# Input x loaded by column blocks, and its transposes spread through the first group of products

### Which function is being tuned?

```python
def rms_norm(x, g):
    xf = x.astype(jnp.float32)
    y = xf * lax.rsqrt(jnp.mean(xf * xf, axis=-1, keepdims=True) + RMS_EPS)
    return (y * g.astype(jnp.float32)).astype(x.dtype)

def swiglu(h, w_in, w_out):
    gate, up = jnp.split(h @ w_in, 2, axis=-1)
    return (jax.nn.silu(gate) * up) @ w_out
...
D_MODEL, SEQ, D_FF = 1024, 512, 2816
x = x + 0.5 * swiglu(rms_norm(x, ffn_norm[0, 0]), ffn_w_in[0, 0], ffn_w_out[0, 0])   # the first block
```

### Which lines change?

`x` is loaded as four blocks of 256 columns (two x tiles each) in place of four blocks of 128 rows. The first weight chunk is issued ahead of all of them; x block 0 comes behind it, then the parameters, x block 1, weight chunk 1, x blocks 2 and 3, and the remaining chunks. TensorE turns only the tiles 0 and 1 at the start, then the parameters; the tiles 2 and 3, 4 and 5, 6 and 7 are turned inside the first group, each pair behind the products of the first k of the chunks j = 0, 1 and 2, and into the banks 4 to 7. VectorE handles the tiles of the first update in pairs: two copies out of the banks, two low parts, two sums of squares. The sum over the partitions that `rstd` needs is issued behind the first k of chunk 3 in the first group, where it was behind the first k of chunk 2. ScalarE runs a one-column copy ahead of everything else. The landing place of x gets its own name at another address.

```diff
--- before.py
+++ after.py
@@ -144,6 +144,8 @@
             wt_lo, wt_hi, gate, up, part = tensors(
                 c, wt_lo=((SLOTS, 3, 2, P), F32R), wt_hi=((SLOTS, 3, 2, P), F32R), gate=((2, T), F32), up=((2, T), F32),
                 part=((2, 2, HT), F32))
+        with ExitStack() as c:
+            (_, x_in_rows) = tensors(c, x_gap=((FT, T), F32), x_in_rows=((TB, D), F32))
         with ExitStack() as c:
             x_rows, par_rows = tensors(c, x_rows=((TB, D), F32), par_rows=((2, P), F32))
         with ExitStack() as c:
@@ -398,7 +400,7 @@
                 m = ph["order"][i]
                 if u == 0:
                     dve.wait_ge(x_turned, i + 1)
-                    dve.tensor_copy(x[:, m], bank[m][:, :]).then_inc(x_new, 1)
+                    dve.tensor_copy(x[:, m], bank[4 + m % 4][:, :]).then_inc(x_new, 1)
                     return
                 if i == KT - 1:
                     dve.wait_ge(w_used, ph["c0"])
@@ -424,6 +426,18 @@
                     return
                 dve.wait_ge(ssq_ready, KT * ph["ssq"] + i)
                 dve.tensor_tensor(ssq[:, :], ssq[:, :], square[:, i % 2], ALU.add).then_inc(ssq_ready, 1)
+
+            if u == 0:
+                for i in range(0, KT, 2):
+                    for m in (i, i + 1):
+                        new_x(m)
+                    if i == 0:
+                        dve.wait_ge(par_ready, 2)
+                    for m in (i, i + 1):
+                        low(m)
+                    for m in (i, i + 1):
+                        add_squares(m)
+                return
 
             first, ahead = (0, 4) if ph["order"] == IN_ORDER else (4, 2)
             if u is not None:
@@ -437,8 +451,6 @@
                     add_squares(first - 1)
                 for i in range(first, first + ahead):
                     new_x(i)
-                if u == 0:
-                    dve.wait_ge(par_ready, 2)
             for i in range(first, KT):
                 if p is not None:
                     low(i)
@@ -886,13 +898,17 @@
                         if first:
                             pe.wait_ge(xg_lo_ready, KT * ph["prep"] + place(ph, k) + 1)
                         for m in range(4):
-                            if first and k == 0:
+                            if first and k == 0 and c0 == 0:
+                                pe.wait_ge(par_ready, 2)
+                            elif first and k == 0:
                                 pe.wait_ge(x_new, KT * ph["x"] + place(ph, m) + 1)
                             if half == 1 and k == 0 and m == 3:
                                 pe.wait_ge(rstd_step, 2 * ph["rstd"] + 1)
                             last = products(pe, bank[4 * half + m][:, :], s, kk * 512 + m * P,
                                             xg_hi[:, k], xg_lo[:, k], k == 0, k == KT - 1)
-                        if first and ph["stat"] is not None and j == 2 and kk == 0:
+                        if first and c0 == 0 and kk == 0 and j < KT // 2 - 1:
+                            turn_x(pe, j + 1)
+                        if first and ph["stat"] is not None and j == (3 if c0 == 0 else 2) and kk == 0:
                             spread_squares_pe(pe, ph)
                     last.then_inc(w_used, 1)
 
@@ -979,9 +995,12 @@
 
 
         def start_load(sp, load_chunks):
-            for b in range(TB):
-                sp.dma_start(x_rows[:, b, :], x_in[0, b * P:(b + 1) * P, :]).then_inc(x_landed[b], 16)
+            def columns_of_x(i):
+                cols = slice(i * 2 * P, (i + 1) * 2 * P)
+                sp.dma_start(x_in_rows[:, :, cols], x_in[0].rearrange("(b p) n -> p b n", p=P)[:, :, cols]).then_inc(x_landed[i], 16)
+
             load_chunks(range(1))
+            columns_of_x(0)
             for first, n, v in PAR_LOADS:
                 sp.dma_start(par_rows[first % P:first % P + n * KT, first // P, :],
                              v.rearrange("(k p) -> k p", p=P)).then_inc(par_landed, 16)
@@ -989,7 +1008,11 @@
                 row = PAR_QK - P + i * NG
                 for half in range(2):
                     sp.dma_start(par_rows[row:row + NG, 1, half * HD:(half + 1) * HD], v).then_inc(par_landed, 16)
-            load_chunks(range(1, G_CHUNKS))
+            columns_of_x(1)
+            load_chunks(range(1, 2))
+            for i in range(2, KT // 2):
+                columns_of_x(i)
+            load_chunks(range(2, G_CHUNKS))
 
         def start_pool(pool):
             pool.memset(ident[:, :], 0.0).then_inc(id_zero, 1)
@@ -998,22 +1021,27 @@
                                pattern=[[-1, P]], channel_multiplier=1).then_inc(const_ready, 1)
             pool.memset(ones[:, :], 1.0).then_inc(const_ready, 1)
 
+        def turn_x(pe, i):
+            pe.wait_ge(x_landed[i], 16)
+            for m in (2 * i, 2 * i + 1):
+                if m >= 4:
+                    pe.wait_ge(x_new, m - 3)
+                for b in range(TB):
+                    last = pe.transpose(bank[4 + m % 4][:, b * P:(b + 1) * P], x_in_rows[:, b, m * P:(m + 1) * P], ident[:, :])
+                last.then_inc(x_turned, 1)
+
         def start_pe(pe):
             pe.wait_ge(const_ready, 2)
-            for m in range(KT):
-                for b in range(TB):
-                    if m == 0:
-                        pe.wait_ge(x_landed[b], 16)
-                    last = pe.transpose(bank[m][:, b * P:(b + 1) * P], x_rows[:, b, m * P:(m + 1) * P], ident[:, :])
-                last.then_inc(x_turned, 1)
+            turn_x(pe, 0)
             pe.wait_ge(par_landed, 16 * (len(PAR_LOADS) + 4))
-            pe.wait_ge(x_new, 2)
             rows_b = PAR_EXT - P
             pe.transpose(bank[0][:, 0:P], par_rows[:, 0, :], ident[:, :]).then_inc(par_turned, 1)
             pe.transpose(bank[1][:, 0:rows_b], par_rows[0:rows_b, 1, :], ident[0:rows_b, 0:rows_b]).then_inc(par_turned, 1)
 
         def start_act(act):
             rows_b = PAR_EXT - P
+            act.wait_ge(const_ready, 2)
+            act.activation(stat[:, 3, 0:1], ones[:, 0:1], ACT.Copy)
             split_hi(act, 0)
             act.wait_ge(par_turned, 2)
             act.activation(par[:, 0:P], bank[0][:, 0:P], ACT.Copy).then_inc(par_ready, 1)
```

### Where does the old version spend its time?

The page is one execution under the profiler, slowest core; times in us unless marked ns, Lnnn a source line. Parts: engine busy times, 40 slices in busy tenths (PEclk is TensorE's granted clock), DMA queues, the critical chain, the costliest instruction groups (busy, mean ns, idle before and its releaser), DMA issues.

```text
span 2471.8 us, 50253 instructions
## 1 busy us (share of the span) xinstructions
PE 2398.6 (97%) x19930; PEld 2075.6 (84%) x19930; DVE 1499.5 (61%) x2329; ACT 1100.8 (45%) x1959; POOL 717.2 (29%) x357
## 2 busy tenths in 40 slices
PE   8999999998989999999999999999999899999998
PEld 6999887777777899988888889998888777799987
DVE  7987456456763798744332157874363576798643
ACT  4555334634553355523343244543353574455522
POOL 4100443332434400143434440004444102400142
PEclk9999999999999999999999999999999999999999
DMA  4333323210001233333344443333232241233331
GB/s 146 98 107 110 100 75 107 77 48 4 5 5 60 87 106 107 102 102 94 113 134 145 145 134 88 102 110 102 96 109 94 72 152 36 85 103 102 114 99 60
DMA packets 248381, 230.81 MB, mean 93 GB/s; under 512 B 17464, under 2 KB 186584, under 8 KB 248216
## 3 DMA queue, kind: packets, MB, share of 16 engines
q1 hardware_dynamic: 248216, 228.47, 29.7%
HBM read 213.73 MB, written 14.68 MB: 92 GB/s over the span
## 4 chain that ended last, share of the span: by engine, by line
PE 85%; DVE 9%; ACT 3%; issue 2%; DMA 0%; SPq 0%; DVEq 0%; ACTq 0%
PE bank L377 10%; PE bank L378 10%; PE bank L379 10%; PE bank L910 9%; PE bank L912 8%; PE bank L911 8%; PE bank L384 6%; PE bank L386 6%; PE bank L385 6%; DVE xa L637 2%; PE bank L1694 1%; ACT probs L2630 1%; DVE xa_lo L667 1%; PE bank L1652 1%; PE bank L1308 1%
## 5 line engine op out<-in xcount | busy, mean ns | idle before, releaser
L352 POOL TENSOR_TENSOR w_lo<-w_raw,w_hi 128x1024 fp32r<-128x1024 f32 x248 | 612.9, 2478 | 1546.5 <-ACT w_hi L347 1539.3
L347 ACT ACTIVATE w_hi<-w_raw 128x1024 fp32r<-128x1024 f32 x248 | 259.5, 1056 | 533.5 <-PE bank L379 373.8
L687 DVE TENSOR_TENSOR hid_hl<-hid,hid_hl 128x512 fp32r<-128x512 f32 x80 | 185.8, 2326 | 213.6 <-ACT hid_hl L681 213.6
L379 PE MATMUL bank<-hid_hl,w_lo 128*128 128x512 f32 x640 | 249.0, 389 | 0.0
L377 PE MATMUL bank<-hid_hl,w_hi 128*128 128x512 f32 x640 | 249.0, 389 | 0.0
L378 PE MATMUL bank<-hid_hl,w_hi 128*128 128x512 f32 x640 | 249.0, 389 | 0.0
L384 PE MATMUL bank<-w_hi,xg_hi 128*128 128x512 f32 x576 | 226.9, 394 | 0.0
L386 PE MATMUL bank<-w_lo,xg_hi 128*128 128x512 f32 x576 | 224.4, 390 | 0.0
L385 PE MATMUL bank<-w_hi,xg_lo 128*128 128x512 f32 x576 | 224.2, 389 | 0.0
L910 PE MATMUL bank<-xa_hi,w_hi 128*128 128x256 f32 x768 | 217.7, 283 | 5.0 <-ACT bank L706 5.0
L911 PE MATMUL bank<-xa_lo,w_hi 128*128 128x256 f32 x768 | 217.3, 283 | 0.0
(11 more groups left out here) (347 smaller groups left out, 5825.2 us busy)
## 6 DMA issues: line engine op xcount, KB each, us to landing
w_raw<-in_ffn_w_in SPq DMA_DIRECT2D x352, 256.0 KB, 3.2
w_raw<-in_ffn_w_out SPq DMA_DIRECT2D x176, 256.0 KB, 2.9
w_raw<-in_w_kv SPq DMA_DIRECT2D x96, 256.0 KB, 3.1
w_raw<-in_rwkv_w_rkv SPq DMA_DIRECT2D x48, 256.0 KB, 2.9
w_raw<-in_attn_w_q SPq DMA_DIRECT2D x48, 256.0 KB, 3.1
k_dram<-stage SPq DMA_DIRECT2D x6, 1024.0 KB, 4.6
v_dram<-stage SPq DMA_DIRECT2D x6, 1024.0 KB, 5.6
keys<-k_dram SPq DMA_DIRECT2D x24, 256.0 KB, 3.5
```

The lines of the kernel that those rows point to most:

```text
L347: act.activation(w_hi[:, s, :], w_raw[:, s, :], ACT.Copy).then_inc(w_hi_ready, 1)
L352: pool.tensor_tensor(w_lo[:, s, :], w_raw[:, s, :], w_hi[:, s, :].bitcast(F32), ALU.subtract).then_inc(w_lo_ready, 1)
L379: return pe.matmul(o, lo, x_hi, start=False, stop=stop)
L687: dve.tensor_tensor(low, hid_source(k, i), hi.bitcast(F32), ALU.subtract).then_inc(hid_lo_ready, 1)
```

### How fast was the old version?

| what | value |
|---|---|
| time, median of 3 runs | 2482.11 us (2480.05 to 2483.34) |
| the profiled execution: its time, its span | 2473.52 us, 2471.8 us |
| TensorE matmul busy, whole span | 2398.6 us (97%) |
| VectorE, ScalarE, GpSimd busy | 61%, 45%, 29% |
| granted TensorE clock, mean; in every stretch up to 120 us | 0.991; 1.00 |
| the four loads of x: issued from, for; what the chain waits for them | 0.82 us, 1.83 us; 6.04 us, to 8.27 us |
| the parameter loads: first issued, last one begun, that one's length | 3.81 us, 8.69 us, 0.58 us |
| stretch 31 to 38 us: TensorE busy | 6.57 of 7.00 us |
| stretch 38 to 45 us: TensorE, VectorE, GpSimd busy | 6.66, 7.00, 6.63 of 7.00 us |
| stretch 45 to 80 us: TensorE busy | 35.00 of 35.00 us |
| stretch 80 to 120 us: TensorE, VectorE busy | 38.62, 36.45 of 40.00 us |

### What happened to the run time?

Change in run time: +0.38%.

The changed kernel takes 2491.53 us (median of 13 runs, 2485.88 to 2496.95) beside 2480.05 us of the kernel before in the same sessions (median of 13, 2475.66 to 2492.57). The ratio is 1.0038, with a 95% interval from 1.0025 to 1.0050: slower by 9.4 us, with 6.2 to 12.4 us as the interval (0.0038, 0.0025 and 0.0050 times 2480.05 us). The ratio is not the quotient of the two medians, which stand 11.5 us apart; the difference lies inside the interval.

A forecast was written before the change was run, and what follows sets the result against it. It took the first group's start and the time rstd is known, with VectorE's chain behind it, as the bound. rstd 8.3 us later gave 2482.1 + 8.3 = 2490.4 us; predicted 2490.0 us, range 2485.5 to 2494.0, slower with chance 0.78.

The forecast's parts named there:

- strongest counter-case: VectorE's chain and chunk 4 have slack, only TensorE's order counts: 3.0 us earlier, 4.2 us of transposes later, 2483.3 us; no own chance.
- The wait at chunk 3: First group, S (first product) about 12.8 us: chunk 3's low part ready at S + 24.1 us, TensorE wants it at S + 20.7.
- The chain from the last turned tile to that low part: Last pair turned by S + 17.95 us, ScalarE free near S + 20.6, split 1.05 us, GpSimd 2.40 us later: S + 24.1.
- The clock behind the waits: Products behind chunk 3's wait: one k priced at 12 x 0.229 = 2.75 us, with no term for a slower clock.
- The transposes: 24 transposes move between the first group's products, at 5.05/29 = 0.174 us each: 4.2 us of cost.
- The start: Parameters turned at 10.2 us instead of 13.21 us, 2.6 us more to the first product: about 12.8 us, 3.0 us earlier.
- The sum again: Partition sum on TensorE starts at S + 26.9 = 39.7 us against 31.43 us, so rstd comes 8.3 us later.
- What follows rstd: Group 1, waiting for chunk 4, and the seven-product stage, waiting for VectorE, shift by the same 8.3 us; nothing takes it back.

### Why was the prediction right, and where its terms were off?

**The main cause.** The kernel got slower because rstd, the factor of the first norm, is known 10.3 us later (its square root begins at 47.05 us instead of 36.71 us), although the first product comes 3.9 us earlier (11.93 instead of 15.80 us). Two places in the programs do this. First, the partition sum was put two k later on TensorE: with this one line changed in the kernel before, the time rose by 6.7 us (3.7 to 9.7). Second, the high part of weight chunk 3 stands in ScalarE's order behind the last pair of x tiles, and that pair is now turned in the middle of the first group: with the high part moved ahead of that pair, the changed kernel came down from a ratio of 1.0038 to 1.0011, and the stage behind, which works with a scheme of seven products on inputs made from rstd, went on 6.1 us earlier.

**Direction and size: right.** The prediction was 2490.0 us, slower, with a sum that put rstd, and with it the end of the kernel, 8.3 us later; measured were 2491.53 us and 9.4 us (6.2 to 12.4). Its strongest counter-case, slack behind rstd and only TensorE's own order counting (2483.3 us), is excluded by the kernel with the late sum, which has the same TensorE work and took 6.7 us more.

**The wait at chunk 3: right in place and kind.** The prediction had the low part of weight chunk 3 ready at 36.9 us and TensorE there at 33.5 us; measured were 36.42 us, with a wait of 3.86 us. The chain from the last turned tile to that low part was taken as 6.15 us and took 6.87 us (29.55 to 36.42 us), 0.7 us more: the low part alone took 2.85 us where the forecast had 2.40 us.

**The clock behind the waits: left out.** The prediction priced the 12 products behind that wait at 2.75 us, full speed. They took 5.28 us, because the granted clock was at 0.50 (1.2 GHz) after TensorE had stood still for 3.86 us. With TensorE fed 30 transposes that nothing reads during the wait, the clock stayed at 1.00 and the same 12 products took 2.86 us. The first 12 products took 16.07 - 11.93 = 4.14 us, six of them at 0.43 us each, another 1.4 us that wasn't in the sum.

The page "TensorE: Matmul & The Clock Gate" of the Trainium skill, section "Wait — 56ns, not 53.3ns?", has start-to-start times of 426.7 ns at 512 columns for the slower clock and 215.7 ns for the faster. This case's trace agrees at the slower one (0.43 us). At the faster it shows 0.23 us, and for this kernel the measured spacing decides.

**The transposes: too dear.** The prediction took 0.174 us each from a row of 29 transposes in 5.05 us, 4.2 us for 24. Between the products, eight took 0.79 us (16.07 to 16.86 us), so 24 cost 2.4 us. The mean hid two speeds, as the stretches of the kernel before show when they are asked for x_rows alone (us, busy time and count, granted clock, DMA): 5 to 7 transposes per us at first, 9 to 10 later.

```profile
8.35:9.35 1.00, 1.00 (x5) 1.00 1.00 323
...
11.35:12.35 1.00, 1.00 (x9) 1.00 1.05 324
12.35:13.35 1.00, 1.00 (x10) 1.00 0.92 280
```

**The start: a little earlier than said.** 11.93 us instead of 12.8 us, since the parameters could be turned at 9.05 us instead of 10.2 us.

**The sum again, by what was measured**, for the partition sum on TensorE: 5.5 us for two more k, 4.0 us for the hole at chunk 3 (32.40 to 36.42 us), 2.5 us for the half clock behind it, 1.4 us for the half clock at the start, 2.4 us for the transposes, less 3.9 us for the earlier start and 1.4 us for the two waits that the kernel before had in its first group (0.92 us for a low part of x, 0.48 us for the sum of squares): 10.5 us, against a measured 41.70 - 31.43 = 10.3 us. The errors in the forecast's terms partly cancelled: clock 3.9 us and the chain behind the last turned tile 0.7 us too little, transposes 1.8 us and start 0.9 us too much, together 1.9 of the 2.0 us by which the sum came later than forecast (41.70 against 39.7 us). So the mechanism was right, and that the total came out so near was in part luck.

**What follows rstd: two chains, not one.** The prediction said that the second group of products, which waits for weight chunk 4, and VectorE's chain behind rstd shift by the same amount. From the square root to where the seven-product stage goes on, it took 55.35 us before (36.71 to 92.06 us) and 56.73 us after (47.05 to 103.78 us), so the stage moved by 11.7 us for 10.3 us. The 1.4 us more belong to chunk 4: ScalarE rounds it behind the square root, TensorE waits 5.75 us for it and then runs at half clock until about 55.4 us. With chunk 4 rounded ahead of the square root, that stretch took 53.21 us (46.60 to 99.81 us). That is 3.5 us less, of which 2.0 us lie in a shorter run of VectorE's eight instructions that make xa, the stage's input (13.96 us in place of 16.01 us). The chains of work say the same: in the changed kernel the chain runs through chunk 4 and TensorE's products from 51.40 to 96.98 us, in the kernel before and with chunk 4 rounded early through VectorE. So chunk 4 and TensorE's groups were the longer of the two chains, where the prediction had VectorE's chain set the stage's time. Little of it lasts: rounding chunk 4 early brought the stage 4.0 us forward, but TensorE then stood still for 3.46 us ahead of the stage and ran its first 24 products there at half clock, and at a copy some 40 us further on only 1.7 us were left. The ratio was 1.0039 (1.0022 to 1.0057).

### What carries over to other kernels?

When work is moved out of an engine's idle start into a busy stretch, look at what stands behind it in the other engines' program order: here a weight's rounding, which had nothing to do with x, was caught behind the last x tile. Starting the products 3.9 us earlier did not make the kernel faster, because the value that the next stage needs came 10.3 us later; time such a change by when that value is known. And price a new wait on TensorE as the wait plus the products at half clock behind it: here 3.86 us and another 2.4 us. That second part is not fixed: behind a wait of 3.88 us at the same place, in the kernel with chunk 4 rounded early, the same 12 products took 4.25 us, 1.4 us more than at full speed. For the same reason look at where the next wait forms before counting a removed one as gained: with chunk 4 rounded early, 1.7 us were left of 4.0 us.

### What did the runs show of the hardware that was not expected?

- Behind a wait of 3.86 us the granted clock read 0.50 over the following 5.5 us, behind one of 5.75 us 0.59 over 5.2 us. Shorter waits went either way: in the profile of the kernel before, a wait of 2.14 us ahead of the first product was followed by products 0.23 us apart. In the profile of the same kernel with the partition sum late, the same wait of 2.14 us was followed by two such products and then by eight at 0.43 us, with a granted clock of 0.51 from 18.1 to 21.5 us.
- In the first microseconds the granted clock reads 1.00 while the work runs at half speed: between 11.9 and 14.6 us the changed kernel's products stand 0.43 us apart under a granted clock of 1.00. Its stretch shows it:

```profile
11.90:14.60 2.70, 2.67 (x6) 2.14 (x7) 1.78 (x3) 1.76 (x3) 0.00 (x0) 1.00 1.03 340
```

- How long the slow start lasts differs from run to run: 6 products in the profile of the changed kernel, 8, 10 and 12 in those of its three variants (chunk 3 early, chunk 4 early, kept busy at the wait), with the same work on TensorE up to there. The Trainium skill, "TensorE: Matmul & The Clock Gate", section "What's actually happening", tells of one kernel that had 6, 11 or 14 slow matmuls at its start; these four traces agree that the number varies.
- A VectorE instruction of two inputs took several times as long beside GpSimd's: adding one tile of squares took 0.68 us, and 2.63 us while GpSimd made a low part (17.50 to 19.90 us in the kernel before). That one waited for the other is not shown here; the two times are.
